# Expert weights loaded as single 1 MB ring slots instead of 2 MB pairs of slots, in a decoder trunk with top-2-of-8 experts

**Profile.** How to read it: one execution, slowest core, us unless ns; L and a number is a source line. 1 busy time by engine, 2 the same in 40 slices (tenths; PEclk the granted TensorE clock), 3 DMA queues, 4 the chain that set the end, 5 groups by cost and what they waited for, 6 DMA issues and landing times.

```text
span 1515.2 us, 24141 instructions
## 1 busy us (share of the span) xinstructions
PE 1478.5 (98%) x9616; PEld 1175.2 (78%) x9616; DVE 922.0 (61%) x1519; ACT 738.0 (49%) x1153; POOL 1.6 (0%) x10
## 2 busy tenths in 40 slices
PE   8999999999999999979999999999999999999995
PEld 7978899999999788966766776676667667766763
DVE  5778676665557776666644484564566455846643
ACT  6346655444453466445534453553455345535533
POOL 0000000000000000000000000000000000000000
PEclk9999999999999999979999999999999999999998
DMA  8353345545543532079999999999999999999992
GB/s 341 110 197 110 112 168 166 167 164 177 173 154 112 195 114 83 1 297 428 427 426 427 427 428 423 423 428 428 427 420 424 428 427 428 426 421 425 428 428 107
DMA packets 38557, 450.55 MB, mean 297 GB/s; under 512 B 4272, under 2 KB 4400, under 8 KB 5936
## 3 DMA queue, kind: packets, MB, share of 16 engines
q1 hardware_dynamic: 38016, 447.82, 73.0%
q10 hardware_dynamic: 432, 1.23, 0.2%
HBM read 447.99 MB, written 1.05 MB: 296 GB/s over the span
## 4 chain that ended last, share of the span: by engine, by line
PE 85%; DMA 8%; DVE 4%; issue 1%; ACT 1%; SPq 0%; DVEq 0%; ACTq 0%
PE pj L1584 17%; PE pj L1586 17%; PE pj L1585 16%; PE s L2023 10%; PE ob L2046 5%; DMA raw<-m_u 5%; DMA raw<-m_g 3%; PE tp L1584 3%; PE tp L1586 3%; PE tp L1585 3%; DVE w_lo L1427 2%; PE ob L1593 1%; PE ob L1689 1%; PE s L1652 1%; PE tp L1960 1%
## 5 line engine op out<-in xcount | busy, mean ns | idle before, releaser
L1427 DVE TENSOR_TENSOR w_lo<-raw,w_hi 128x1024 fp32r<-128x1024 f32 x336 | 394.0, 1219 | 289.5 <-ACT w_hi L580 287.7
L580 ACT ACTIVATE w_hi<-raw 128x1024 fp32r<-128x1024 f32 x336 | 335.9, 1052 | 128.4 <-DMA raw<-m_g 56.6
L1584 PE MATMUL pj<-x_hi,w_hi 128*128 128x272 f32 (+1 forms) x1120 | 329.1, 294 | 2.6 <-DVE x_lo L1041 1.2
L1586 PE MATMUL pj<-x_hi,w_lo 128*128 128x272 f32 (+1 forms) x1120 | 320.3, 286 | 0.0
L1585 PE MATMUL pj<-x_lo,w_hi 128*128 128x272 f32 (+1 forms) x1120 | 319.9, 286 | 0.0
L570 ACT ACTIVATE w_hi<-raw 128x1024 fp32r<-128x1024 f32 (+1 forms) x180 | 187.0, 1042 | 147.8 <-PE pj L1586 147.8
L932 DVE TENSOR_TENSOR w_lo<-raw,w_hi 128x1024 fp32r<-128x1024 f32 (+1 forms) x180 | 217.0, 1207 | 39.1 <-ACT w_hi L570 38.1
L1584 PEld LDWEIGHTS pj<-x_hi,w_hi 128*128 128x128 f32 x1120 | 210.4, 188 | 7.3 <-DVE w_lo L932 2.2
L1585 PEld LDWEIGHTS pj<-x_lo,w_hi 128*128 128x128 f32 x1120 | 210.9, 188 | 0.8
L1586 PEld LDWEIGHTS pj<-x_hi,w_lo 128*128 128x128 f32 x1120 | 210.8, 188 | 0.0
L2023 PE MATMUL s<-raw,outb 128*64 128x256 f32 x1792 | 206.2, 382 | 0.0
(11 more groups left out here) (314 smaller groups left out, 1624.2 us busy)
## 6 DMA issues: line engine op xcount, KB each, us to landing
raw<-m_g SPq DMA_DIRECT2D x56, 2048.0 KB, 15.2
raw<-m_u SPq DMA_DIRECT2D x56, 2048.0 KB, 16.1
raw<-m_d SPq DMA_DIRECT2D x56, 2048.0 KB, 16.5
raw<-w_in SPq DMA_DIRECT2D x40, 1024.0 KB, 5.0
raw<-f_g SPq DMA_DIRECT2D x11, 1024.0 KB, 4.9
raw<-f_u SPq DMA_DIRECT2D x11, 1024.0 KB, 4.9
raw<-w_out SPq DMA_DIRECT2D x8, 1024.0 KB, 4.9
raw<-f_d SPq DMA_DIRECT2D x8, 1024.0 KB, 4.9
```

The lines of the kernel that those rows point to most:

```text
L580: act.activation(ring(w_hi, i, 4, 256), expert_half(at, i % 2), ACT.Copy).then_inc(hi_done, 1)
L1427: dve.tensor_tensor(ring(w_lo, i, 4, 256), src, ring(w_hi, i, 4, 256).bitcast(F32), ALU.subtract).then_inc(lo_done, 1)
L1584: pe.matmul(out, l_hi, r_hi, start=first, stop=False)
L1586: return pe.matmul(out, l_lo, r_hi, start=False, stop=last)
```

**Timings so far.**

| what | value |
|---|---|
| time, median of 3 (range) | 1516.58 us (1516.07 to 1517.04) |
| profiled execution, its own time | 1517.04 us |
| its span in the trace | 1515.2 us |
| PE busy | 1478.5 us, 98% |
| DVE, ACT busy | 922.0 us, 61%; 738.0 us, 49% |
| chain that ended last | PE 85%, DMA 8%, DVE 4% |
| `m_g`, `m_u`, `m_d` transfers | 56 each of 2048 KB, median 15.2, 16.1, 16.5 us to landing |

**Reference program.**

```python
D_MODEL = 1024; N_EXPERTS = 8; TOP_K = 2; D_FF_EXPERT = 3584

def swiglu(h, wg, wu, wd):
    return (jax.nn.silu(h @ wg) * (h @ wu)) @ wd

def moe_ffn(h, router, wg, wu, wd):
    logits = jnp.einsum('bld,de->ble', h, router).astype(jnp.float32)
    top_v, top_i = lax.top_k(logits, TOP_K)
    w = jax.nn.softmax(top_v, axis=-1)
    comb = jnp.sum(jax.nn.one_hot(top_i, N_EXPERTS, dtype=jnp.float32) * w[..., None], axis=-2)
    y = jnp.zeros_like(h)
    for e in range(N_EXPERTS):
        y = y + comb[..., e:e + 1] * swiglu(h, wg[e], wu[e], wd[e])
    return y
```

**Patch.** Each expert transfer loads one slot of 1 MB (8 KB on each partition, where it was 16 KB), waits for that slot's own consumer and raises that slot's own semaphore; the host lays the weights out to match, so that each 1 MB piece is contiguous. The consumers wait for the slot's own semaphore. Besides, in the last unit of a pair VectorE makes four of its splits ahead of the small expert's product `hbs`, and one behind it, where all five stood behind it. The loads of an expert that overflows its slots change in the same manner.

```diff
-        def expert_source(e, kind, n):
+        def expert_source(e, kind, n, half):
             w = {"g": m_g, "u": m_u, "d": m_d}[kind]
-            return w[bass.ds(e, 1), n].rearrange("a p c -> p (a c)")
-
-        def expert_slots(at):
-
-            i = at % RING
-            both = raw[:, i:i + 2, :] if i < NRAW else raw2[:, i - NRAW:i - NRAW + 2, :]
-            return both.rearrange("p a c -> p (a c)")
-
-        def landed_at(at):
-            return landed[at % RING // 2 * 2]
+            return w[bass.ds(e, 1), n, half].rearrange("a p c -> p (a c)")
...
             def expert_piece(at, e, p):
                 kind, n, half = job_order()[p]
-                assert half == 0 and at % 2 == 0
-                wait_free(at + 1)
-                sp.dma_start(expert_slots(at), expert_source(e, kind, n)).then_inc(landed_at(at), 16)
+                wait_free(at)
+                sp.dma_start(expert_slot(at), expert_source(e, kind, n, half)).then_inc(landed[at % RING], 16)
 
             def pair_loads(t, big_e, small_e):
                 p = 0
                 while p < JOB:
                     size = place_of(p)[1]
-                    for k in range(p, p + size, 2):
+                    for k in range(p, p + size):
                         expert_piece(big_at(t, k), big_e, k)
-                    for k in range(p, p + size, 2):
+                    for k in range(p, p + size):
                         expert_piece(small_at(t, k), small_e, k)
                     p += size
...
                 at = big_at(b, i // 2)
-                act.wait_ge(landed_at(at), landing(at))
+                act.wait_ge(landed[at % RING], landing(at))
...
                     if n == UNITS - 1:
                         hT_part(b, n)
+                        used(4)
                     elif n:
                         used(5)
                     else:
...
                     dve.tensor_tensor(hbs, SB[1][:, 0:256], sgs, ALU.mult).then_inc(small_hm, 1)
-                used(5)
+                used(1)
...
                     at = small_at(t, p)
-                    pe.wait_ge(landed_at(at), landing(at))
+                    pe.wait_ge(landed[at % RING], landing(at))
...
-    up = [np.ascontiguousarray(a[w][0].reshape(NE, 2, 4, P, UNITS, 512).transpose(0, 4, 3, 1, 2, 5)).reshape(
-        NE, UNITS, P, 4096) for w in ("moe_w_gate", "moe_w_up")]
+    up = [np.ascontiguousarray(a[w][0].reshape(NE, 2, 4, P, UNITS, 512).transpose(0, 4, 1, 3, 2, 5)).reshape(
+        NE, UNITS, 2, P, 2048) for w in ("moe_w_gate", "moe_w_up")]
```

More of the change, by code:

```diff
@@ L452, in over_landing @@
         def over_landing(p):
-            slot = p % NRAW // 2 * 2
-            last = (OVER0 - 1 - slot) // RING * RING + slot
+            last = (OVER0 - 1 - p % NRAW) // RING * RING + p % NRAW
             return landing(last) + (p // NRAW + 1) * 16
@@ L538, in _ @@
                     for p, (kind, n, half) in enumerate(job_order()):
[L539 to L542, removed]
+                        sp.wait_ge(lo_done, o * HJOB + 2 * (MOE0 + JOB * BIGS + max(0, p - NRAW + 1)))
+                        sp.dma_start(raw[:, p % NRAW, :], expert_source(e, kind, n, half))\
+                            .then_inc(landed[p % NRAW], 16)
             for c in range(0, KD, 2):
@@ L582, in split_over @@
             def split_over(o, i):
-                act.wait_ge(landed[i // 2 % NRAW // 2 * 2], o * (JOB // NRAW * 16) + over_landing(i // 2))
+                act.wait_ge(landed[i // 2 % NRAW], o * (JOB // NRAW * 16) + over_landing(i // 2))
                 act.wait_ge(half_used, o * HJOB + (BIGS * HJOB + i - NHALF + 1))
@@ L2212 @@
     by_two = [0, 512]
-    up = [np.ascontiguousarray(a[w][0].reshape(NE, 2, 4, P, UNITS, 512).transpose(0, 4, 3, 1, 2, 5)).reshape(
-        NE, UNITS, P, 4096) for w in ("moe_w_gate", "moe_w_up")]
-    down = np.ascontiguousarray(a["moe_w_down"][0].reshape(NE, UNITS, 2, 2, P, D).transpose(0, 1, 4, 2, 3, 5)).reshape(
-        NE, UNITS, P, 4096)
+    up = [np.ascontiguousarray(a[w][0].reshape(NE, 2, 4, P, UNITS, 512).transpose(0, 4, 1, 3, 2, 5)).reshape(
+        NE, UNITS, 2, P, 2048) for w in ("moe_w_gate", "moe_w_up")]
+    down = np.ascontiguousarray(a["moe_w_down"][0].reshape(NE, UNITS, 2, 2, P, D).transpose(0, 1, 2, 4, 3, 5)).reshape(
+        NE, UNITS, 2, P, 2048)
     w_in = pieces(a["w_in"], in_starts, 256)
```

**Effect.** New time over old: 1.0109, so slower.

The changed kernel takes 1532.49 us (median of 4, 1532.30 to 1533.64) against 1516.61 us: ratio 1.0109, 95% interval 1.0095 to 1.0124, so 15.9 us slower. The forecast was 1523 us, 1512 to 1532: the side was right, but 6.4 us were forecast where 15.9 came, and the time lies just above the range. The profiled execution took 1534.25 us, with a span of 1532.4 us.

The account below looks back on a forecast made before the run. The prediction took the full DMA stream of expert weights to bound the kernel: 1516.6 us plus 8 for later landing and product, less 1.5 for shorter waits, gave 1523 us, range 1512 to 1532; slower 0.63, same 0.17, faster 0.2.

Parts of the forecast that it names:

- The stream is full, and the landings form the line that the engines follow: Expert phase, from 654 us on: DMA share 1.01 at 427 and 425 GB/s, queue saturated, so weight landings pace the engines.
- Pieces of half the size run at 421 GB/s: Expert weight stream: 352.3 MB in 336 pieces at an estimated 421 GB/s, against 427 with 2 MB pieces.
- So the big down pair lands near 1488: End of the expert stream: the last big down weights land near 1488 us, where it was 1482.0.
- The product stands 3.9 us behind the landing: End of the last pair: product behind VectorE's splits, 3.9 us after the landing, at 1492, about 8 us later than 1483.91.
- What follows is unchanged: After TensorE's last transposes: the rest of the kernel takes as long as before, so nothing is added.
- Freeing slots singly gives nothing while the queue is full: Weight ring in the expert phase: releasing slots one by one gains nothing while the DMA queue is full.
- The 1.5 us that the sum took off for finer landings: Waits for expert weights: finer landings shorten them, taking 1.5 us off the forecast time.
- The strongest other way: Expert phase: half-size pieces keep 427 GB/s, TensorE is the limit, time 1513 us; no separate chance, faster overall 0.2.

**Why the forecast had the side right and the size wrong.**

**The main cause.** After the change the experts' weights arrive in runs of 8 KB for each partition in place of 16 KB, and the DMA stream, which was full before, runs at 420 GB/s and not at 427. With that run length alone, still in 168 transfers of 2 MB, the kernel took 1529.89 us, 13.25 of the 15.9 us. The number of transfers is not it: with 336 of them the stream had 420 GB/s too. The landing of the last big down weights in that run gives an estimate of what one packet costs: 1494.83 against 1482.00 us is 12.8 us, by then 167 transfers had brought 8 more data packets to each of 16 DMA engines, and 12.8 us / 1336 is 9.6 ns for a packet. The Trainium skill, DMA: Bandwidth & Descriptors, section Bandwidth, gives about 10.5 ns for a packet at the floor of small transfers, which GpSimd issued there; by that figure the estimate would be 168 x 8 x 10.5 ns = 14.1 us, and the trace's 12.8 us agrees with its size. The Trainium skill, DMA: Bandwidth & Descriptors, section Anatomy of one DMA — SWDGE (gpsimd) path, says that writing the semaphore costs about a cycle; the 420 GB/s with 336 and with 168 transfers agree.

The other two parts, taken one after another: single slots in place of pairs of slots, with VectorE's old order, give 2.9 us back (1526.96 against 1529.89, near what can be told apart); the new order, four splits of the weights ahead of the small expert's product, costs 5.5 us on top (1532.49). 13.25 - 2.9 + 5.5 = 15.85 us. Taken in another order the parts would be others: with pairs of slots the new order alone costs 21.5 to 23.5 us.

**"The stream is full, and the landings form the line that the engines follow": right.** The landing of the last big down weights came 14.4 us later and the time grew by 15.9 us.

**"Pieces of half the size run at 421 GB/s": right, with some luck.** It was read from a stretch at the start of the kernel before, where 8 KB runs had a full queue at 422 and 416 GB/s, but a second queue with smaller packets shared it. The experts' stream then had 420.

**"So the big down pair lands near 1488": this is the step that failed. The term was mis-sized; 1496.4 was measured, 14.4 us later than before and not 6.** The sum was bytes over rate from the first issue on. On the kernel before, with 427 GB/s, the same sum gives 656 + 825 - 5 = 1476, but its trace shows 1482.0. The slower stretches are 4 of these 6 us (from 654 to 1480 us that trace has a mean of 425 GB/s, by which the sum gives 1480); the rest may be the completion of the last piece. So the forecast set a landing without these 6 us beside a measured one that has them, and 6 of the 14.4 us of delay vanished; 420 GB/s in place of 421 is 2 more. Scaling what the trace has, 826 us x (427/420 - 1) = 13.8 us on top of 1482.0, gives 1495.8, and with transposes 3.9 us behind the landing in place of 1.9 about 1532 us in all. That this comes out so close is in part luck, as the 2.9 us that single slots give and what the new order costs above those 2 us nearly cancel.

**"The product stands 3.9 us behind the landing": right for the changed kernel**, 3.4 us from the second slot's landing to the product and 3.8 us to TensorE's transposes (the terms that it was added up from, 1.06 + 1.06 + 1.22 + 0.4, make 3.7). **"What follows is unchanged": near for the very end, but the same wait in the pairs ahead was left out.** From the transposes to the end of the span the changed kernel takes 32.2 us, where it was 31.3. But the wait was counted only once, as a shift of the end. It is a wait at the end of each of four pairs (6.3, 0.9, 3.3 and 2.0 us), in which TensorE frees no slots, with a lower clock after the first, third and fourth. In the changed kernel the order cost 5.5 us. Some 1.9 us of it are a later landing of the last big down weights (1496.36, and 1494.49 with the old order put back), with the stream at 400 and 389 GB/s between 900 and 940 us; the rest is the wait at the end. With the order alone changed and transfers of 2 MB it cost 23.5 us: behind the second pair's wait no load was issued for 15.4 us, where it was 9.5, and in the next gap the stream fell to 180 GB/s for 5 us. Matmuls without use in the wait took 6.8 of those 23.5 us away; the clock was at its full level after the second, third and fourth waits, and the stream still ran short (403 GB/s behind the second).

**"Freeing slots singly gives nothing while the queue is full": borne out while the queue is full, but with VectorE's new order and pairs of slots it isn't full.** With the old order the last slot of the big down weights landed at 1494.49 with single slots and at 1494.83 with pairs, so the stream gained next to nothing. What came earlier was the first of the two slots, at 1492.04, 2.8 us ahead of the pair's landing, and the time fell by 2.9 us. Under the new order single slots are worth 18.9 us (1551.43 with pairs, 1532.49 with single slots, both in 8 KB runs). With pairs, a load waits for the consumer of its second slot, and the product for a landing of 2 MB; where TensorE stands still for some us, that empties the queue. The 1.5 us that the sum took off for finer landings had no row behind it; with the old order it was 2.9.

**The strongest other way, "427 GB/s with half-size pieces", fell** with the rate itself. How the 18.9 us divide between the earlier issue and the earlier landing was not tried.

**What to carry to other kernels.**

Where a stream is full for most of the time, its rate is the first term: look for a stretch of the same kernel with the other run length, and scale the measured time of the stream by the two rates, instead of adding bytes over rate to a start. Keep the run on each partition long even if the transfers get small. Before a wait is moved ahead of an engine that frees the ring, follow it past its own length: when does the next load get issued, does the queue last until then, and at what clock does TensorE come back.

**What the runs showed that was not expected.**

- The length of the run on a partition counts at this size still: 427 GB/s at 16 KB, 420 at 8 KB, whether in 1 MB or in 2 MB transfers, by estimate 9.6 ns for each further data packet of an engine.
- Transfers to 64 partitions ran at 215 GB/s between 720 and 840 us with a DMA share of 1.01, half the rate of those to 128, and at 348 GB/s between 1600 and 1700 us of the same execution. The cause stays open.
- With only VectorE's order changed, four waits of TensorE of 3.1 to 5.4 us, 15.4 us together, made the kernel 23.5 us longer: more than they lasted, as a stream that is full otherwise can't make up what it lost.
